# Twelve chunk buffers instead of six for the second expert mixture, six of them carved from the arena

## The edit

The columns from 10000 of the arena, which until now only the branch for overflowing tokens used, become six more chunk buffers, `more`. Of each pair's twelve chunks the first six go to the ring and the last six to `more`. For the first pair ScalarE issues the loads of these six chunks, after the last mixing step and ahead of the output projection. For the other seven pairs SyncE issues all loads, each when the chunk in the same place of the pair before has been used. The scratch of the norm ahead of the mixture moves to the start of the arena. The branch for overflowing tokens waits for the early loads, uses the buffers, and loads the six chunks again at its end.

```diff
@@ -279,6 +279,7 @@
 MOE2_CH = E2 * 3 * F2 // GROUP
 STREAM_CH = ALIGN_0 + PAD_1 + MOE1_CH + BLOCK2_CH + PAD_2 + MOE2_CH
 assert STREAM_CH % RING == 0
+LAST_AT = STREAM_CH - MOE2_CH
 def stream(i):
@@ -373,6 +374,8 @@
         late_at = signal("late_in")
         ctx_at = signal("context_in")
         pos_at = signal("positions_in")
+        more_in = [signal(f"more_chunks_in{n}") for n in range(RING)]
+        again_in = signal("chunks_in_again")
         gain_at = signal("final_gain_in")
         out_at = signal("out_written")
         pe_done = signal("pe_done")
@@ -442,16 +445,25 @@
                             nc.vector.tensor_reduce)
+        more = A[:, 10000:10000 + RING * CHUNK_COLS].rearrange("p (r n) -> p r n", r=RING)
         @block.sync
         def _(sp):
             for n in range(RING):
                 sp.dma_start(ring[:, n, :], stream_in[n]).then_inc(chunk_in[n].handle, 16)
-            with sp.Fori(1, STREAM_CH // RING) as again:
+            with sp.Fori(1, LAST_AT // RING + 1) as again:
                 for n in range(RING):
                     sp.wait_ge(used.handle, (again - 1) * RING + n + 1)
                     src = stream_in[bass.ds(again * RING + n, 1), :, :].rearrange("a p n -> (a p) n")
                     sp.dma_start(ring[:, n, :], src).then_inc(chunk_in[n].handle, 16)
+            with sp.Fori(1, E2 // 2) as p:
+                for n in range(2 * RING):
+                    sp.wait_ge(used.handle, (p - 1) * 12 + (LAST_AT + n + 1))
+                    src = stream_in[bass.ds(p * 12 + (LAST_AT + n), 1), :, :].rearrange("a p n -> (a p) n")
+                    dst, landed = (ring, chunk_in[n]) if n < RING else (more, more_in[n - RING])
+                    sp.dma_start(dst[:, n % RING, :], src).then_inc(landed.handle, 16)
         def take(pe):
@@ -2628,9 +2640,12 @@
             def pe_pair(pe, p, first, final):
                 def chunk(n):
-                    pe.wait_ge(chunk_in[n % RING].handle,
-                               (p * 2 + (at["used"] // RING + n // RING + 1)) * 16)
-                    return ring[:, n % RING, :]
+                    if n >= RING:
+                        pe.wait_ge(more_in[n - RING].handle, (p + 1) * 16)
+                        return more[:, n - RING, :]
+                    pe.wait_ge(chunk_in[n].handle, (p + (at["used"] // RING + 1)) * 16)
+                    return ring[:, n, :]
                 pe.wait_ge(xg_at.handle, p + (at["xg"] + 1))
                 for m in range(2):
@@ -2722,7 +2737,7 @@
             @block.scalar
             def _(a):
                 gathered_out(a, 0)
-            overflow(P, 2, 1, stream_at, flag_at[0], gate)
+            overflow(P, 2, 1, stream_at, flag_at[0], gate, True)
             @block.vector
             def _(v):
@@ -2754,12 +2769,15 @@
                 s.next(n)
             return [(accd.handle, accd.count - 3 + n // 2) for n in range(KD)]
-        def overflow(R, J, P, stream_at, flag_at, gate):
-            fring = carve(10000, [RING, CHUNK_COLS])
+        def load_more(a, n, landed):
+            return a.dma_start(more[:, n, :], stream_in[LAST_AT + RING + n]).then_inc(landed.handle, 16)
+        def overflow(R, J, P, stream_at, flag_at, gate, restore=False):
+            fring = more
             zero = {"used": 0, "silu": 0, "gated": 2, "acc": 1}
             sems = (f_used, f_silu, f_gated, f_acc)
@@ -2781,8 +2799,11 @@
             @block.scalar
             def _(a):
                 a.wait_ge(*flag_at)
-                more = a.value_load(flag[0:1, 0:1])
-                with a.If(more != 0):
+                any_over = a.value_load(flag[0:1, 0:1])
+                with a.If(any_over != 0):
+                    if restore:
+                        for n in range(RING):
+                            a.wait_ge(more_in[n].handle, 16)
                     with a.Fori(0, R) as e:
                         for j in range(J):
                             with a.Fori(0, P) as p:
@@ -2795,6 +2816,11 @@
                                         .then_inc(f_in.handle, 16)
                                 pair_of(1, a, r)
+                    if restore:
+                        a.wait_ge(f_acc.handle, R * J * P + 1)
+                        for n in range(RING):
+                            load_more(a, n, again_in)
                     a.wait_ge(f_weight.handle, R * J + 2)
                     for s in (f_in, f_used, f_silu, f_gated, f_acc, f_turned):
                         a.sem_clear(s.handle)
@@ -2803,8 +2829,8 @@
             @block.tensor
             def _(pe):
                 pe.wait_ge(*flag_at)
-                more = pe.value_load(flag[0:1, 0:1])
-                with pe.If(more != 0):
+                any_over = pe.value_load(flag[0:1, 0:1])
+                with pe.If(any_over != 0):
                     with pe.Fori(0, R * J * P) as r:
                         pe.wait_ge(f_in.handle, (r + 1) * (16 * RING))
                         pair_of(0, pe, r)
@@ -2816,13 +2842,15 @@
                             last = turn(b2[f // 2][:, f % 2, t * 128:t * 128 + 128], src, ident)
                     last.then_inc(f_turned.handle, 1)
                     pe.wait_ge(f_turned.handle, 2)
+                    if restore:
+                        pe.wait_ge(again_in.handle, 16 * RING)
                     pe.sem_inc(f_weight.handle, 1)
             @block.vector
             def _(v):
                 v.wait_ge(*flag_at)
-                more = v.value_load(flag[0:1, 0:1])
-                with v.If(more != 0):
+                any_over = v.value_load(flag[0:1, 0:1])
+                with v.If(any_over != 0):
                     nc.vector.memset(acc, 0.0).then_inc(f_acc.handle, 1)
                     v.sem_inc(f_gated.handle, 2)
                     with v.Fori(0, R * J) as e:
@@ -2938,13 +2966,16 @@
             @block.scalar
             def _(a):
                 a.wait_ge(*pe_done.all())
+                a.wait_ge(*dve_done.all())
+                for n in range(RING):
+                    load_more(a, n, more_in[n])
                 a.dma_start(late[:, 0:D], late_in[:, LATE_USED:]).then_inc(*gain_at.next(16))
             clear_sums()
             project(WO_CH, MIX, KD, block.vector, None,
                     lambda b, n: add_residual(b, n, mod2[:, 16:24, 0]))
             tap("x2", xT[:, :, :])
             combine = route_grouped(norm(xT[:, :, :], hT[:, :, 0:S], V("norm2_g_2"), mod2[:, 24:32, 0],
-                               mod2[:, 32:40, 0], at=W0))
+                               mod2[:, 32:40, 0], at=0))
             skip(PAD_2)
             after = moe_pairs(E2, STREAM_CH - MOE2_CH, combine, mod2[:, 40:48, 0])
```

## The program it belongs to

```python
def moe_ffn(h, router_w, router_b, w_gate, w_up, w_down):      # h: 256 x 1024
    probs = jax.nn.softmax(h @ router_w, axis=-1)
    sel = probs + router_b
    ...                                     # the best of 4 groups, then the top 2 experts in it
    combine = ...                           # 256 x 16, weights of the two picked experts
    out = jnp.zeros(h.shape, jnp.float32)
    for e in range(16):
        he = (jax.nn.silu(h @ w_gate[e]) * (h @ w_up[e])) @ w_down[e]
        out = out + combine[:, e:e + 1] * he
    return out

x = x + mod_x[2] * mixer_output(...)        # ends in a 1024 x 1024 product, "output projection"
hx2 = modulate(rmsnorm_2(x, norm2_g), mod_x[3], mod_x[4])
x = x + mod_x[5] * moe_ffn(hx2, ...)
return rmsnorm_2(x, final_norm_g)
```

## Baseline

| | us |
|---|---|
| time before, median of 3 runs (lowest, highest) | 2639.85 (2636.89, 2641.61) |
| the profiled execution's own time | 2630.67 |
| its span in the profile | 2628.8 |
| output projection on TensorE, start to end | 2292.9 to 2322.4 |
| products with expert chunks (second mixture), start of first to end of last | 2358.1 to 2614.2 |
| busy over the whole span: TensorE products, VectorE, ScalarE | 2432.5, 557.1, 429.8 |

### Its profile

The page is one execution under the profiler, slowest core; times in us unless marked ns, Lnnn a source line. Parts: engine busy times, 40 slices in busy tenths (PEclk is TensorE's granted clock), DMA queues, the critical chain, the costliest instruction groups (busy, mean ns, idle before and its releaser), DMA issues. The chain is left out here.

```text
span 2628.8 us, 37674 instructions
## 1 busy us (share of the span) xinstructions
PE 2432.5 (93%) x15604; PEld 1525.7 (58%) x15605; DVE 557.1 (21%) x1176; ACT 429.8 (16%) x821; POOL 35.1 (1%) x28
## 2 busy tenths in 40 slices
PE   7998899999999898999999999999997987678887
PEld 5787678888787774444444444444445555554444
DVE  2224320001234223000100100000023236521222
ACT  2223110001223113001100110000011143220001
POOL 0001000000001000000000000000000000000000
PEclk9999999999999899999999999999999998889999
DMA  8335444443335464999899899989991124329996
GB/s 332 136 137 204 168 176 144 145 159 128 128 129 209 156 230 187 386 389 396 321 387 392 330 384 388 389 318 393 389 371 65 48 80 167 130 103 395 386 386 280
DMA packets 92009, 659.78 MB, mean 251 GB/s; under 512 B 10112, under 2 KB 11520, under 8 KB 12288
## 3 DMA queue, kind: packets, MB, share of 16 engines
q1 hardware_dynamic: 89568, 649.11, 63.4%
q10 hardware_dynamic: 2336, 9.09, 0.9%
HBM read 657.11 MB, written 1.05 MB: 250 GB/s over the span
## 5 line engine op out<-in xcount | busy, mean ns | idle before, releaser
L434 PE MATMUL bank<-ring,arena 128*64 128x512 f32 (+2 forms) x5712 | 1059.7, 528 | 32.9 <-DMA ring<-stream_dram 26.7
L434 PEld LDWEIGHTS bank<-ring,arena 128*64 128x64 f32 (+1 forms) x5712 | 427.0, 137 | 646.7 <-issue 593.6
L434 PE MATMUL bank<-hT,ring 128*128 128x256 f32 (+1 forms) x2432 | 588.6, 403 | 19.6 <-ACT hT L717 10.7
L434 PEld LDWEIGHTS bank<-hT,ring 128*128 128x128 f32 x2432 | 468.4, 194 | 127.6 <-issue 66.3
L434 PE MATMUL bank<-arena 64*64 64x64 f32 (+5 forms) x4848 | 321.6, 255 | 46.2 <-DVE arena L3468 17.2
L434 PEld LDWEIGHTS bank<-arena 64*64 64x64 f32 (+4 forms) x4848 | 292.3, 157 | 107.5 <-issue 42.0
L434 PE MATMUL bank<-arena,ring 128*128 128x256 f32 (+3 forms) x944 | 208.0, 382 | 1.7 <-issue 1.7
L434 PEld LDWEIGHTS bank<-arena,ring 128*128 128x128 f32 (+3 forms) x944 | 172.7, 185 | 34.5 <-issue 4.6
L2415 DVE TENSOR_TENSOR arena<-arena,bank 128x512 f32<-128x512 f32 x28 | 19.3, 688 | 763.1 <-PE bank L434 763.1
L434 PE MATMUL bank<-ring,hT 128*32 128x512 f32 x576 | 80.0, 658 | 20.5 <-ACT hT L610 13.1
L434 PE MATMUL bank<-arena,const 128*128 128x256 f32 (+4 forms) x240 | 66.5, 428 | 34.3 <-ACT arena L670 10.8
(11 more groups left out here) (369 smaller groups left out, 1114.5 us busy)
## 6 DMA issues: line engine op xcount, KB each, us to landing
ring<-stream_dram SPq DMA_DIRECT2D x618, 1024.0 KB, 7.3
arena<-late_dram ACTq DMA_DIRECT2D x1, 2432.0 KB, 8.5
const<-const_dram ACTq DMA_DIRECT2D x1, 1664.0 KB, 11.8
xT<-x_dram ACTq DMA_DIRECT2D x1, 1024.0 KB, 14.9
hT<-ctx_dram ACTq DMA_DIRECT2D x1, 1024.0 KB, 5.8
late<-late_dram ACTq DMA_DIRECT2D x1, 1024.0 KB, 7.6
out<-arena SPq DMA_DIRECT2D x4, 256.0 KB, 2.1
vec<-vec_dram ACTq DMA_DIRECT2D x1, 748.0 KB, 15.7
```

The lines of the kernel that those rows point to most:

```text
L434: return nc.tensor.matmul(out, lhsT, rhs, start=start, stop=stop)
```

## Expected

TensorE's waits for the weight stream in the second mixture were taken as the bound: 25.6 us plus 23 x 0.14 made 28.8 us, of which 26 us was expected to go, giving 2614 us, range 2608 to 2623.

## Measured

Faster: a run takes 1.2% less time than it did.

| | before | after |
|---|---|---|
| time, median (lowest, highest), us | 2639.44 (2636.89, 2641.61) | 2606.11 (2602.68, 2609.90) |
| the profiled execution's own time, us | 2630.67 | 2609.90 |
| its span and mean clock | 2628.8, 0.970 | 2608.0, 0.964 |
| first product with an expert chunk to the end of the last | 2358.1 to 2614.2: 256.1 us | 2368.0 to 2593.5: 225.5 us |

The ratio is 0.9879 with a 95% interval from 0.9862 to 0.9896, so 27 to 36 us were saved. The stage that the change touches is 30.6 us shorter. The two spans differ by only 20.8 us, because the profiled execution of the kernel after reached the stage 9.9 us later than that of before. It was already 9.8 us later at the output projection (2302.7 against 2292.9 us), in code that is the same in both; its granted clock was lower there (0.95 against 0.97 in the first 262 us).

A forecast was written before the change was run, and what follows sets the result against it.

The forecast's parts named there:

- head start: Second mixture: six chunks landing before the stage; at 385 GB/s only these count, saving 6 x 2.72 = 16 us.
- The rate: Second mixture's weight stream: 385 GB/s at 0.94 share with six full buffers; deeper buffering should hold it near full share.
- The price of a wait: TensorE in the second mixture: 23 waits, 25.6 us, plus 0.14 us each in the products behind them, 28.8 us.
- The stream behind TensorE: Second mixture: at 414 GB/s the stream stays ahead and nearly all of 28.8 us goes; 26 us was taken.
- The clock: Second mixture, rival without its own chance: TensorE granted 0.9 clock, not 1.00, adding 23 to 25 us, ending near 2639 us.

## Afterwards

### Why the prediction of the direction was right and the size too small

The forecast was 2614 us, a gain of 26 us, with a range from 2608 to 2623 us. The measured time was 2606.11 us, 1.9 us below the range. Where the gain comes from was named correctly; its size was cut short by two terms of the sum, and the range left no place for what the executions differ in. With both terms as measured the forecast would have been about 2609 us, just inside the range; the last 3 us lie outside the stage, and no run shows a cause for them.

**The main cause.** In the second mixture the stream of weight chunks stood still once per pair of experts because its six buffers were full. TensorE uses no chunk for 7.9 us of each pair, the six buffers fill, and the stream falls to 4 GB/s in one window of 2 us and to 229 GB/s in the next, a loss of 2.9 us at its full 422 GB/s. That held a pair at 32.64 us, while the stream needs 29.8 us for a pair's twelve chunks when it runs without a pause, and TensorE needs 28.63 us. With the six further buffers the stream runs at 422 GB/s throughout instead of 385, and with six chunks loaded early TensorE never waits for it. The stage went from 256.1 to 225.5 us, 30.6 us less, and the whole kernel by 1.21% (1.04 to 1.38), 27 to 36 us.

**Room and head start.** The prediction gave the head start 16 us by itself, if the rate should stay at 385 GB/s. That step was wrong, though the point forecast didn't go by it. With the six chunks loaded early but a ring of six from the second pair on, the stage shrank by 1.6 us and the kernel by nothing that could be measured (ratio 0.9995, 0.9981 to 1.001): the stream merely paused for 10 us, with every buffer full. With twelve buffers and nothing loaded early it shrank by 17.5 us. Together they give 30.6 us, so 11.5 us belong to neither alone: a head start is worth something only where there is room to keep it.

**The rate.** The prediction said that the stream's 0.94 share at 385 GB/s came with full buffers, and that deeper buffering should hold it near its full share. Right: 421 or 422 GB/s in every middle window, and 422 GB/s with a ring of eight buffers too. It took the unhindered rate as 414 GB/s, from the window from 2380 to 2412 us, which holds a short gap of its own: from 2384 to 2386 us the stream moved 295 GB/s, and that alone takes 8 GB/s off the mean of the 32 us. The Trainium skill, in HBM Reference, Specifications (TRN2), puts a core that streams alone at about 425 GB/s, bounded by its 16 DMA engines; the trace agrees, with 422.

**The price of a wait.** This was the first term that was mis-sized. The waits of TensorE were listed with 25.6 us in 23 waits, and the prediction added 0.14 us for each, which made 28.8 us: 16 products take 3.65 us behind a wait, and 16 within 48 a third of the listed 10.52 us, 3.51 us. But a listed duration ends with the last product, while the next one starts ahead of that end. From start to start 48 products take 10.30 us, 3.43 us per 16, so a wait costs 0.22 us more than it is listed with. 25.6 + 23 x 0.22 = 30.7 us, and 30.6 were measured. The same price fits three other kernels, each reckoned from the 225.5 us of a stage without waits: 11 waits of 10.7 us in all with twelve buffers and none loaded early give 238.6 us (238.6 measured), 8 waits of 7.7 us with a ring of eight 235.0 (235.0), and 5 waits of 4.6 us with three chunks early 231.2 (231.1).

**The stream behind TensorE.** This was the second. Of the 28.8 us the prediction counted only 26, as it expected the stream near its full share and not at it; no row gave the 2.8 us held back. They came too: not one wait for a DMA is left. The margin wasn't wide, however. Per pair the stream is 29.81 - 28.63 = 1.2 us slower than TensorE. With three chunks loaded early instead of six, the pairs ran at 28.63 us at first and at 29.8 us later, TensorE waited 4.6 us for the stream, and the stage took 231.1 us, 5.6 us more.

**The clock.** The rival in the prediction was a lower granted clock, 0.9 instead of 1.00, once TensorE never pauses. It didn't come: the clock was 1.00 in every middle window of the stage, with TensorE busy in 32.00 of 32.00 us.

**The range.** Of the gain of 33.3 us between the medians, the stage accounts for 30.6. The rest lies within the measurement. The code ahead of the stage is the same, but in the profiled executions of six kernels the first product with an expert chunk came anywhere from 2358.1 to 2368.3 us, and 13 executions of the kernel before on a later occasion ran from 2628.22 to 2644.93 us, the fastest at a mean granted clock of 0.971 and the slowest at 0.965. A lower end 6 us below the forecast held neither that spread nor an error of 5 us in the gain.

### What to carry to other kernels

Size a ring of buffers by the consumer's longest stretch without a release, not by its mean rate. Here that stretch, from one issue of loads to the next, was 11.5 us (7.9 us without a chunk and the first products after it). By itself it is the time of only 4.6 chunks at 2.49 us each (1.049 MB at 422 GB/s), and six buffers would seem enough. Two things come on top. The stream brings nearly nothing for some 1.6 us more after the loads are issued (from 2515.3 to about 2516.9 us), so 13.1 us have to be bridged, 5.3 chunks. And some buffers are already full when the stretch begins: after the issue at 2503.8 us the stream ran only to 2514.0 us, 10.2 us or 4.1 chunks, so 1.9 of the six were taken. 5.3 + 1.9 = 7.2 buffers is an estimate from these rows; six lost 2.9 us per pair, and eight lost nothing. A head start is a reserve that lasts only if there are buffers to keep it in; here the first three early chunks then saved 2.5 us each on average, and the next three 1.9 us, up to the point where the consumer's own pace sets the time. And to price waits, compare the periods from start to start of a whole step with and without them, not the listed idle time.

### What the runs showed of the hardware that was not expected

Loading the early chunks beside the output projection cost TensorE nothing that the trace shows: its 128 products took 29.53 us, against 29.51 us before, at a DMA share of 0.71 instead of 0.39.

A stall can cost nearly twice its length. In the kernel with six chunks loaded early and a ring of six from the second pair on, the second pair waited once for 2.1 us, and the 16 products after the wait took 5.35 us. The blocks of 16 behind waits of up to 1.3 us took 3.65 us, 1.7 us less:

```profile
2408.40 5.35 PE L437 MATMUL bank<-ring,arena 128*64 128x512 f32 x16 [2.09 <-DMA ring<-stream_dram]
...
2433.36 3.65 PE L437 MATMUL bank<-ring,arena 128*64 128x512 f32 x16 [1.28 <-DMA ring<-stream_dram]
```

Windows of that kernel show a granted clock of 0.50 (1.2 instead of 2.4 GHz) from 2409 to 2412 us, and 1.00 up to 2408 us:

```profile
2409.00:2410.00 1.00, 1.00 (x6) 0.45 (x4) 0.00 (x0) 0.00 (x0) 0.00 (x0) 0.50 1.01 426
...
2411.00:2412.00 1.00, 1.00 (x4) 0.30 (x2) 0.00 (x0) 0.00 (x0) 0.00 (x0) 0.50 0.97 410
```

It happened once, behind the longest wait of that kernel, so that the wait brought it about is likely but not shown. With it the price of the waits accounts for this stage too: 225.5 + 23.2 + 19 x 0.22 + 1.7 = 254.6 us, and 254.5 were measured. The 23 waits before the change, none over 1.3 us, were spared it. The Trainium skill, in TensorE: Matmul & The Clock Gate, Part 1, explains the lower level as the gate's default, which activity releases; the fall behind a wait agrees with that.
